# Expert 0's first matrix loaded beside the end of the mixing, in a one-core hybrid decoder layer

## The chip, the cores and the metric

One core of one Trainium2 chip (trn2) runs the whole layer. The metric is the device time of one execution in microseconds (us); less is better. TensorE (PE) does matmuls and transposes into PSUM, VectorE (DVE), ScalarE (ACT) and GpSimd (POOL) work elementwise, and SyncE (SP) issues every transfer from device memory, all on one queue that 16 DMA engines serve.

## The reference, cut to what matters

256 tokens of width 1024, all in float32: a mixing layer (block-sparse causal attention beside a gated linear recurrence, one input and one output projection), cross-attention into 256 memory tokens, and a routed expert layer (4 of 32 experts per token). Each stage is normalised first and added to the residual `h`; a last norm follows.

```python
h = h + jnp.concatenate([moba_o, hg_o], axis=-1) @ w_out[l]
h = h + cross_attention(rmsnorm(h, ln_x_g[l]), mem, ln_mem_g[l], wq_x[l], wkv_x[l], wo_x[l])
logits = (xt @ w_router).astype(jnp.float32) + b_router.astype(jnp.float32)   # xt: third norm of h
top_v, top_i = lax.top_k(logits, TOP_K)
hcat = xb @ w1[e] + b1[e]                    # w1[e]: 1024 x 2048, 8 MiB
...
return act @ w2[e] + b2[e]                   # w2[e]: 1024 x 1024, 4 MiB
```

The 32 experts' matrices are 384 MiB of the bytes that the kernel reads.

## The kernel before, in words

**Dense part.** The weights of all projections come as 68 pieces of 512 KB in a written order (`piece_order`, lines 73 to 80), into a ring of four slots. Counted from 0, pieces 40 to 43 are the first halves of W_O0 and W_O1 (output projection of the mixing), 44 and 45 the first half of X_V1, 46 to 49 the second halves of W_O0 and W_O1, 50 and 51 the second half of X_V1, 52 to 55 X_Q0, 56 to 59 X_Q1 (queries of the cross-attention), 60 to 67 C_O1 and C_O0 (its output projection). A piece is issued by SP (L445) when the piece four before it is split (waits L443 and L444). ACT copies it rounded into `w_hi` (L681), once PE has used the piece four before it; then DVE (L987, first half) and POOL (L621, second half) subtract to get the remainder; then PE multiplies in three passes (L1503).

**The order on each engine is written out by hand**, and an engine works strictly in that order. ACT, around the change: pieces 50, 51, statistics of the second norm, pieces 52, 53, the rounded rows (L688), pieces 54, 55, the kept X_V1 (L823), pieces 56, 57, 58, the kept X_Q0 (`keep_group`, L730, needed by the scores of head 0, L1686), piece 59, a table load, piece 60 (L851), the exponentials of head 0 (`exp_scores`, L833), piece 61. DVE scales those exponentials (`scale_probs`, L1251), and PE turns them (`turn_probs`, L1700) before `more_queries(2)` (piece 58).

**The big loads.** SP's one order of issue: behind pieces 57, 59, 61 and 63 stands one quarter each of expert 0's first matrix (`load_up(0, 0, u)`, L455 by L409, 2 MiB), the first one behind a wait for the first residual (L453). Behind piece 64: a wait for X_Q1 and half of expert 0's second matrix (L458). After the pieces: half of expert 1's second matrix (L463), 8 loads of biases (L468, L469), the other half for expert 0 (L471, waits until every piece is used), the other half for expert 1 (L474, waits for the router's product, L473), then parts of expert 1's first matrix (L476, L481).

**Memory.** `expert_ring` has 12 slots of 1 MiB. Slots 0 to 7 are scratch of the mixing until its last product (`hg_mix_ready`, L1186) and then hold w1 of an expert; `odd_down[:, 3]` is `hnT`, the turned and scaled rows of every norm, the third one included (L974), which the router's matmul reads (L1781). In the loop, `front_ring` (the pieces' ring) is cut into the loop's buffers.

**Router.** DVE finds the 8 greatest logits and their indices (L1295, L1301), casts the indices to float (L1306), compares them with a row of numbers (L1307) and sums (L1312); PE ranks the tokens (L1795 to L1800), DVE makes a one-hot matrix (L1326), PE gathers expert 0's rows (L1813). POOL meanwhile makes the rows' remainders (L634). The biases are split on ACT and DVE in turn (L1354, L892) until `bias_split` is 5.

**Expert loop.** Per expert: 8 units of w1 (L1829), biases, activation, 8 half-units of w2 (L1852), scatter (L1861). SP refills a slot when PE has used it; the first refills are L509 (after unit 1 and 2), L511 (after unit 4), L513 (by L460, after `bias_split`), L514 and L515 (by L409).

Of the kernel before, what the change touches and what calls it, by code (L numbers as in the profile page):

```python
# [11 lines left out]
ALU = mybir.AluOpType  # L12
# [3 lines left out]
P = 128  # L16
D = 1024
KC = D // P
T = 256
TT = T // P  # L20
# [3 lines left out]
GW = 512  # L24
XH, XHD = 4, 256
NE, TOPK = 32, 4
# [5 lines left out]
UNIT = 2048  # L32
PIECE = 2 * GW
RING = 4
# [49 lines left out]
AT = {piece: w for w, piece in enumerate(PIECES)}  # L84
# [7 lines left out]
def build(nc, x, mem, ln_mix_g, w_in, hgrn_lb_logits, hgrn_norm_g, w_out, ln_x_g, ln_mem_g, wq_x,  # L92
          wkv_x, wo_x, ln_moe_g, w_router, b_router, w1, b1, w2, b2, ln_f_g, out):
    ctx = ExitStack()
    with ctx:
        def sb(name, shape, dt=F32):
            return ctx.enter_context(nc.sbuf_tensor(name, shape, dt))
# [31 lines left out]
        hnT = odd_down[:, 3, :].rearrange("p (c t) -> p c t", c=KC)  # L129
# [54 lines left out]
        wr = sb("wr", [P, KC, 64])  # L184
# [4 lines left out]
        elog = sb("elog", [P, TT, NE])  # L189
        top8 = sb("top8", [P, TT, 8])  # L190
        idx8 = sb("idx8", [P, TT, 8], U32)
        idx8f = sb("idx8f", [P, TT, 8])
        sel = sb("sel", [P, TT, NE], BF16)
        before_b = sb("before_b", [P, P], BF16)
        ones_b = sb("ones_b", [P, P], BF16)
# [7 lines left out]
        ring_row = front_ring[:, :, :].rearrange("p u n -> p (u n)")  # L203
# [20 lines left out]
        actT = loop_buf(GW).rearrange("p (q j s) -> p q j s", q=4, j=2)  # L224
        bias_parts = loop_buf(3 * D // 2).bitcast(BF16)
        assert at[0] == 3 * RING * PIECE


        extra_slot = [bias_f[:, 0:UNIT], h[:, :, :].rearrange("p t d -> p (t d)")]
# [20 lines left out]
        ps = ctx.enter_context(nc.psum_tensor("ps", [P, 8, 512], F32))  # L250

        def banks(a, b):
# [30 lines left out]
        hn_turned, hnT_ready = sem("hn_turned"), sem("hnT_ready")  # L283
# [10 lines left out]
        hg_std, hg_mix_ready = sem("hg_std"), sem("hg_mix_ready")  # L294
        mix_turned, mixT_ready = sem("mix_turned"), sem("mixT_ready")
        residual_ready = sem("residual_ready")
        xs_done, xs_max, xs_prob, xs_scaled = sem("xs_done"), sem("xs_max"), sem("xs_prob"), sem("xs_scaled")
        xp_turned, xpT_ready = sem("xp_turned"), sem("xpT_ready")
        xo_done, xo_kept = sem("xo_done"), sem("xo_kept")
        router_done, router_max, router_exp, chosen = (  # L300
            sem("router_done"), sem("router_max"), sem("router_exp"), sem("chosen"))
# [87 lines left out]
        def _(sp):  # L389
# [30 lines left out]
            def load_down(e, odd, v):  # L420
                slots = odd_down[:, 0:4, :] if odd else expert_ring[:, 8:12, :]
                sp.dma_start(slots[:, 2 * v:2 * v + 2, :], down_rows(e)[:, 2 * v:2 * v + 2, :]
                             ).then_inc(odd_loaded[0] if odd else expert_loaded[4], 16)
# [7 lines left out]
            for w, (g, p) in enumerate(PIECES):  # L431
                if w == RING + 1:
                    sp.dma_start(mem_sb, mem[0].rearrange("(t p) d -> p t d", p=P)).then_inc(mem_loaded, 16)
                elif w == 2 * RING:
                    sp.wait_ge(masks_ready, 9)
                    sp.dma_start(wr[:, :, 0:NE], w_router[0].rearrange("(c p) e -> p c e", p=P)).then_inc(router_loaded, 16)
                    sp.dma_start(moe_cols[:, 0:4], ln_moe_g[0, 0:4 * P].rearrange("(p a) -> p a", a=4)).then_inc(gain_loaded, 16)
                    sp.dma_start(moe_cols[:, 4:8].rearrange("p (u a) -> p u a", a=2),
                                 ln_moe_g[0, 4 * P:8 * P].rearrange("(u p a) -> p u a", a=2, p=P)).then_inc(gain_loaded, 16)
                    sp.dma_start(br[:, :], b_router[0].partition_broadcast(P)).then_inc(router_loaded, 16)  # L440
                src, col = group_weights(g)
                if w >= RING:
                    sp.wait_ge(lo_ready[0], w - RING + 1)  # L443
                    sp.wait_ge(lo_ready[1], w - RING + 1)  # L444
                sp.dma_start(raw[:, w % RING, :].rearrange("p (k n) -> p k n", k=2),  # L445
                             src[0, p * 2 * P:(p + 1) * 2 * P, col:col + GW].rearrange("(k p) n -> p k n", p=P)
                             ).then_inc(piece_loaded[w % RING], 16)

                if w == 3 * RING:
                    load_up(1, 1, 0)  # L450
                ahead = w - AT[X_Q1, 0]
                if ahead == 0:
                    sp.wait_ge(residual_ready, 4)  # L453
                if 0 <= ahead < 8 and ahead % 2 == 1:
                    load_up(0, 0, ahead // 2)  # L455
                elif ahead == 8:
                    sp.wait_ge(piece_used, done_count(X_Q1))
                    load_down(0, 0, 0)  # L458
            def load_extra(e, n):
# [6 lines left out]
            for copy in range(4):  # L466
                rows = slice(copy * NE, (copy + 1) * NE)
                sp.dma_start(bias_f[rows, 0:2 * D], b1[0]).then_inc(bias_loaded, 16)  # L468
                sp.dma_start(bias_f[rows, 2 * D:3 * D], b2[0]).then_inc(bias_loaded, 16)  # L469
            sp.wait_ge(piece_used, len(PIECES))  # L470
            load_down(0, 0, 1)  # L471
            sp.wait_ge(xo_done, XH)
            sp.wait_ge(router_done, 1)  # L473
            load_down(1, 1, 1)  # L474
            sp.wait_ge(h_placed, 2)
            load_extra(1, 1)  # L476
            sp.wait_ge(ranked, 1)
# [97 lines left out]
            for t in range(TT):  # L575
                for half in range(2):
                    cols = slice(half * GW, (half + 1) * GW)
# [381 lines left out]
        def _(dve):  # L959
            link = linker(dve, dve_chain)  # L960
# [7 lines left out]
            def norm_gain(norm, n):  # L968

                chunks, cols = split_sources(n)  # L970
                dve.wait_ge(hn_turned, 4 * norm + n + 1)
                g = gains[:, norm, chunks].unsqueeze(2).to_broadcast([P, 4, P])
                src = ps[:, TURN_BANKS[norm][n // 2] + n % 2, :].rearrange("p (c q) -> p c q", c=4)
                nc.vector.tensor_tensor(hnT[:, chunks, cols], src, g, ALU.mult).then_inc(hnT_ready, 1)  # L974

            def rows_lo(pair, n, hi_count):

# [69 lines left out]
            for w in range(8, 11):  # L1047
                if w < 10:
                    for c in (2 * (w - 8), 2 * (w - 8) + 1):
                        cols = slice(c * T, (c + 1) * T)  # L1050
# [39 lines left out]
            for item in order:  # L1090
# [3 lines left out]
                if kind == "proj" and i in (X_K0, X_K1):  # L1094
# [3 lines left out]
                    cols = slice(at8 * P, (at8 + 1) * P)  # L1098
# [13 lines left out]
                elif kind == "level":  # L1112
# [17 lines left out]
                    for half in range(2):  # L1130
                        dve.wait_ge(level_done, 2 * i + half + 1)
                        dst = a_in[:, half * 1024:(half + 1) * 1024]
                        src = banks(2 + 2 * half, 4 + 2 * half).rearrange("p b n -> p (b n)")
                        if i == DIAG:
                            dst, src = (ap.rearrange("p (g t) -> p g t", t=P) for ap in (dst, src))
                        else:
                            dst, src = (ap.rearrange("p (g n two m) -> p g n two m", g=2 * NPAIR, two=2, m=m)[:, :, :, 1, :]
                                        for ap in (dst, src))
                        nc.vector.copy_predicated(dst, mask, src).then_inc(level_kept, 1)
                        dve.wait_ge(level_kept, 2 * i + half + 1)  # L1140
                elif kind == "score":
# [3 lines left out]
                    for t in range(TT):  # L1145
                        cols = slice(0, 128) if t == 0 else slice(128, 384)
# [153 lines left out]
            for t in range(TT):  # L1300
                ins = nc.vector.max_index(idx8[:, t, :], top8[:, t, :], logits[:, t, :])  # L1301
                if t == 0:
                    ins.then_inc(top_found, 1)
            link(ins)
            dve.wait_ge(top_found, 2)
            link(nc.vector.tensor_copy(idx8f[:, :, :], idx8[:, :, :]))  # L1306
            link(nc.vector.tensor_tensor(hits,  # L1307
                                         iota_s[:, 0:NE].unsqueeze(1).unsqueeze(3).to_broadcast([P, TT, NE, TOPK]),
                                         idx8f[:, :, 0:TOPK].unsqueeze(2).to_broadcast([P, TT, NE, TOPK]),
                                         ALU.is_equal))  # L1310
            with nc.allow_low_precision("a sum of at most one 1"):
                nc.vector.tensor_reduce(sel[:, :, :], hits, axis=AX_X, op=ALU.add).then_inc(chosen, 1)  # L1312
# [176 lines left out]
        def _(pe):  # L1489
# [79 lines left out]
            for item in order:  # L1569
                kind, i = item[0], item[1]  # L1570
                if kind == "proj":
                    j = item[2]
# [205 lines left out]
            pe.wait_ge(masks_ready, 9)  # L1778
            for k in range(KC):
                j = k % 2  # L1780
                last = nc.tensor.matmul(ps[64 * j:64 * j + 64, 6, 0:T], wr[:, k, :], hnT[:, k, :],  # L1781
                                        start=(k < 2), stop=(k >= KC - 2))
            last.then_inc(router_done, 1)
            pe.wait_ge(logitsT_ready, 1)
# [258 lines left out]
```

## Time and profile before

| | us |
|---|---|
| median of 3 runs | 1203.16 (1202.89 to 1203.84) |
| the profiled execution, whole | 1203.4 |
| its span, first to last instruction | 1201.7 |
| PE busy / DVE / ACT / POOL | 1126.3 / 387.2 / 255.4 / 119.7 |
| DMA queue of SP, share of 16 engines' span | 89.5% |

The profiled execution is 0.24 us above the median, and 1.7 us of it lie outside the span. All instants below are us from the start of the span. The dense part runs to about 281, the router to about 293, the expert loop to the end.

### The profile page before, as it was taken

How to read it: one execution, taken by the hardware profiler on the slowest of the kernel's cores; microseconds unless marked ns; L12 is line 12 of the kernel's file. 1: busy time of each engine (PE TensorE's matmuls, PEld its weight loads, DVE VectorE, ACT ScalarE, POOL GpSimd, SP SyncE). 2: the span in 40 equal slices, each digit the busy share in tenths (PEclk: the TensorE clock that was granted, in tenths of full speed). 3: DMA queues.
4: the chain of work that ended last, by engine and by line, in shares of the span. 5: the costliest groups of instructions: out<-in, count | busy, mean ns of one | idle time of the engine just before them, and what ended most of it. 6: DMA issues, size and time to landing. Idle time of an engine off the chain costs nothing.

```text
span 1201.7 us, 17699 instructions
## 1 busy us (share of the span) xinstructions
PE 1126.3 (94%) x7074; PEld 570.9 (48%) x7075; DVE 387.2 (32%) x771; ACT 255.4 (21%) x375; POOL 119.7 (10%) x98
## 2 busy tenths in 40 slices
PE   7999999898999999999999999999998899999986
PEld 7978887884333433333333443333333333333332
DVE  7987956536312211121112211111112212111112
ACT  7655445445201100010001100000001101000002
POOL 7442334432000000000000000000000000000000
PEclk9999999999999999999999999999999999999999
DMA  7743344978999999999999999999999999999995
GB/s 260 254 140 106 106 124 144 382 265 315 426 428 430 433 426 428 434 427 435 430 428 432 431 428 432 429 430 433 426 431 426 431 428 432 428 432 430 429 423 238
DMA packets 44781, 444.25 MB, mean 370 GB/s; under 512 B 5532, under 2 KB 5576, under 8 KB 24264
## 3 DMA queue, kind: packets, MB, share of 16 engines
q1 hardware_dynamic: 44744, 443.74, 89.5%
q8 instruction: 26, 0.43, 0.1%
q14 instruction: 11, 0.09, 0.0%
HBM read 442.67 MB, written 1.05 MB: 369 GB/s over the span
## 4 chain that ended last, share of the span: by engine, by line
PE 51%; DMA 35%; DVE 7%; SPq 3%; ACT 2%; issue 1%; DVEq 0%; POOLq 0%; ACTq 0%
DMA expert_ring<-in_w_dram 31%; PE ps L1829 23%; PE ps L1503 11%; PE ps L1852 8%; DMA odd_down<-in_w_dram 3%; SPq L562 2%; PE ps L1861 2%; PE ps L1813 2%; PE ps L1597 1%; DVE w_lo L987 1%; DMA front_ring<-in_wo_x_dram 1%; ACT front_ring L921 1%; PE ps L1837 1%; PE ps L1711 1%; DVE expert_ring L1100 1%
## 5 line engine op out<-in xcount | busy, mean ns | idle before, releaser
L1829 PE MATMUL ps<-expert_ring,front_ring 128*64 128x512 f32 x1264 | 283.3, 602 | 18.0 <-DMA expert_ring<-in_w_dram 17.1
L1829 PEld LDWEIGHTS ps<-expert_ring,front_ring 128*64 128x64 f32 x1264 | 91.8, 139 | 196.0 <-issue 170.9
L1423 DVE TENSOR_SCALAR front_ring<-ps 128x512 f32<-128x512 f32 x32 | 22.1, 691 | 405.2 <-PE ps L1759 405.2
L1829 PE MATMUL ps<-odd_up,front_ring 128*64 128x512 f32 x512 | 118.4, 616 | 12.5 <-DMA odd_up<-in_w_dram 12.2
L1852 PE MATMUL ps<-expert_ring,front_ring 128*64 128x512 f32 x528 | 117.4, 595 | 3.8 <-DMA expert_ring<-in_w_dram 2.1
L621 POOL TENSOR_TENSOR w_lo<-front_ring,w_hi 128x512 fp32r<-128x512 f32 x68 | 102.9, 1518 | 153.4 <-ACT w_hi L681 153.1
L917 ACT ACTIVATE front_ring<-front_ring 128x512 f32<-128x512 f32 x32 | 20.1, 630 | 443.5 <-DVE front_ring L1423 443.5
L1852 PE MATMUL ps<-odd_down,front_ring 128*64 128x512 f32 x496 | 110.1, 595 | 3.0 <-DMA odd_down<-in_w_dram 2.4
L648 POOL TENSOR_TENSOR odd_up<-front_ring,expert_ring 128x512 f32<-128x512 f32 x1 | 1.3, 1264 | 909.4 <-ACT front_ring L955 909.4
L1440 DVE CAST front_ring<-bias_rows 128x64 bf16 (+1 forms) x31 | 6.0, 195 | 236.8 <-PE ps L1852 236.8
L681 ACT ACTIVATE w_hi<-front_ring 128x1024 fp32r<-128x1024 f32 x68 | 71.2, 1055 | 51.7 <-PE ps L1503 42.8
L1829 PEld LDWEIGHTS ps<-odd_up,front_ring 128*64 128x64 f32 x512 | 40.1, 141 | 80.0 <-issue 79.6
L1852 PEld LDWEIGHTS ps<-expert_ring,front_ring 128*64 128x64 f32 x528 | 37.2, 137 | 73.9 <-issue 68.1
L1852 PEld LDWEIGHTS ps<-odd_down,front_ring 128*64 128x64 f32 x496 | 36.4, 137 | 67.2 <-issue 59.1
L1861 PE MATMUL ps<-front_ring 64*128 64x512 f32 x264 | 65.6, 615 | 0.6 <-ACT front_ring L927 0.6
L987 DVE TENSOR_TENSOR w_lo<-front_ring,w_hi 128x512 fp32r<-128x512 f32 x68 | 55.3, 821 | 32.4 <-ACT w_hi L681 32.0
L927 ACT ACTIVATE front_ring<-ps 128x256 f32<-128x256 f32 x32 | 12.3, 384 | 244.7 <-PE ps L1821 244.7
L1813 PEld LDWEIGHTS ps<-front_ring 128*128 128x128 bf16 x1536 | 51.2, 109 | 24.8 <-issue 23.9
L1503 PE MATMUL ps<-A_hi,w_hi 128*128 128x256 f32 x192 | 56.6, 295 | 0.7 <-issue 0.7
L1813 PE MATMUL ps<-front_ring 128*128 128x64 bf16 x1536 | 55.1, 197 | 1.1 <-DVE front_ring L1326 1.1
L1503 PE MATMUL ps<-A_lo,w_hi 128*128 128x256 f32 x192 | 55.8, 291 | 0.0
L1503 PE MATMUL ps<-A_hi,w_lo 128*128 128x256 f32 x192 | 55.7, 290 | 0.0
(251 smaller groups left out, 1325.1 us busy)
## 6 DMA issues: line engine op xcount, KB each, us to landing
expert_ring<-in_w_dram SPq DMA_DIRECT2D x56, 2048.0 KB, 23.2
expert_ring<-in_w_dram SPq DMA_DIRECT2D x26, 4096.0 KB, 32.3
odd_up<-in_w_dram SPq DMA_DIRECT2D x14, 4096.0 KB, 39.6
odd_down<-in_w_dram SPq DMA_DIRECT2D x14, 4096.0 KB, 31.9
h<-in_w_dram SPq DMA_DIRECT2D x16, 1024.0 KB, 40.3
front_ring<-in_w_dram SPq DMA_DIRECT2D x16, 1024.0 KB, 38.3
front_ring<-in_w_in_dram SPq DMA_DIRECT2D x28, 512.0 KB, 4.6
odd_up<-in_w_dram SPq DMA_DIRECT2D x4, 2048.0 KB, 20.3
```

The costliest lines, as they stand in the source:

```text
L562: sp.dma_start(down_slot(odd, v), down_rows(e)[:, v, :]).then_inc(final_down_loaded[odd // 2][v], 16)
L621: nc.gpsimd.tensor_tensor(*weight_lo(w, 1), ALU.subtract).then_inc(lo_ready[1], 1)
L681: nc.scalar.activation(w_hi[:, w % RING, :], raw[:, w % RING, :], ACT.Copy).then_inc(hi_ready, 1)
L917: nc.scalar.activation(sig, glu, ACT.Sigmoid, scale=ALPHA).then_inc(sig_ready, 1)
L927: nc.scalar.activation(sgT, ps[:, 7, 0:T], ACT.Copy).then_inc(sgT_ready, 1)
L987: nc.vector.tensor_tensor(*weight_lo(w, 0), ALU.subtract).then_inc(lo_ready[0], 1)
L1423: nc.vector.tensor_scalar_min(as_banks(glu), h_pair[:, :, :, 0], LIMIT).then_inc(glu_ready, 1)
L1503: last = nc.tensor.matmul(out, stationary[a], moving[b], start=(first and n == 0), stop=(n == 2), skip_group_check=True)
L1813: last = nc.tensor.matmul(ps[:, 6, c * SLOTS:(c + 1) * SLOTS], part[:, t, cols], pick[:, t, :], start=(n == 0), stop=(n == 5))
L1829: last = nc.tensor.matmul(ps[64 * j:64 * j + 64, 4 + c, :], src[:, k, :], by_eights(unit, c, j), start=(k == 0), stop=False)
L1852: last = nc.tensor.matmul(ps[64 * n:64 * n + 64, 6, :], rows[:, kk % 4, kk // 4, :], slot[:, a * D + n * GW:a * D + (n + 1) * GW], start=F ...
L1861: last = nc.tensor.matmul(ps[:, 2 * t + n, :], gate_rows[half, t * P:(t + 1) * P], rows[half, :], start=False, stop=False, skip_group_chec ...
```

## The change

Four things. The quarters of expert 0's first matrix go out behind pieces 50, 52, 54 and 56 instead of 57, 59, 61 and 63, the first behind a wait for `hg_mix_ready` (L1186) instead of the first residual. Half of expert 1's second matrix (L474) goes ahead of the last half of expert 0's (L471), and no longer waits for the router. For that, the rows of the third norm are written to `hnT_moe`, which lies over the loop's buffers `glu`, `lin`, `sig` and `actb`, instead of `hnT`. The indices are compared as they are, without the cast.

```diff
--- before.py
+++ after.py
@@ -189,7 +189,6 @@
         elog = sb("elog", [P, TT, NE])
         top8 = sb("top8", [P, TT, 8])
         idx8 = sb("idx8", [P, TT, 8], U32)
-        idx8f = sb("idx8f", [P, TT, 8])
         sel = sb("sel", [P, TT, NE], BF16)
         before_b = sb("before_b", [P, P], BF16)
         ones_b = sb("ones_b", [P, P], BF16)
@@ -224,6 +223,9 @@
         actT = loop_buf(GW).rearrange("p (q j s) -> p q j s", q=4, j=2)
         bias_parts = loop_buf(3 * D // 2).bitcast(BF16)
         assert at[0] == 3 * RING * PIECE
+
+
+        hnT_moe = ring_row[:, 2 * RING * PIECE - GW:2 * RING * PIECE - GW + UNIT].rearrange("p (c t) -> p c t", c=KC)
 
 
         extra_slot = [bias_f[:, 0:UNIT], h[:, :, :].rearrange("p t d -> p (t d)")]
@@ -448,12 +450,13 @@
 
                 if w == 3 * RING:
                     load_up(1, 1, 0)
-                ahead = w - AT[X_Q1, 0]
+
+                ahead = w - AT[X_V1, 2]
                 if ahead == 0:
-                    sp.wait_ge(residual_ready, 4)
-                if 0 <= ahead < 8 and ahead % 2 == 1:
+                    sp.wait_ge(hg_mix_ready, 1)
+                if 0 <= ahead < 8 and ahead % 2 == 0:
                     load_up(0, 0, ahead // 2)
-                elif ahead == 8:
+                if w == AT[X_Q1, 0] + 8:
                     sp.wait_ge(piece_used, done_count(X_Q1))
                     load_down(0, 0, 0)
             def load_extra(e, n):
@@ -467,11 +470,10 @@
                 rows = slice(copy * NE, (copy + 1) * NE)
                 sp.dma_start(bias_f[rows, 0:2 * D], b1[0]).then_inc(bias_loaded, 16)
                 sp.dma_start(bias_f[rows, 2 * D:3 * D], b2[0]).then_inc(bias_loaded, 16)
+            sp.wait_ge(xo_done, XH)
+            load_down(1, 1, 1)
             sp.wait_ge(piece_used, len(PIECES))
             load_down(0, 0, 1)
-            sp.wait_ge(xo_done, XH)
-            sp.wait_ge(router_done, 1)
-            load_down(1, 1, 1)
             sp.wait_ge(h_placed, 2)
             load_extra(1, 1)
             sp.wait_ge(ranked, 1)
@@ -971,7 +973,8 @@
                 dve.wait_ge(hn_turned, 4 * norm + n + 1)
                 g = gains[:, norm, chunks].unsqueeze(2).to_broadcast([P, 4, P])
                 src = ps[:, TURN_BANKS[norm][n // 2] + n % 2, :].rearrange("p (c q) -> p c q", c=4)
-                nc.vector.tensor_tensor(hnT[:, chunks, cols], src, g, ALU.mult).then_inc(hnT_ready, 1)
+                rows = hnT_moe if norm == 3 else hnT
+                nc.vector.tensor_tensor(rows[:, chunks, cols], src, g, ALU.mult).then_inc(hnT_ready, 1)
 
             def rows_lo(pair, n, hi_count):
 
@@ -1303,10 +1306,9 @@
                     ins.then_inc(top_found, 1)
             link(ins)
             dve.wait_ge(top_found, 2)
-            link(nc.vector.tensor_copy(idx8f[:, :, :], idx8[:, :, :]))
             link(nc.vector.tensor_tensor(hits,
                                          iota_s[:, 0:NE].unsqueeze(1).unsqueeze(3).to_broadcast([P, TT, NE, TOPK]),
-                                         idx8f[:, :, 0:TOPK].unsqueeze(2).to_broadcast([P, TT, NE, TOPK]),
+                                         idx8[:, :, 0:TOPK].unsqueeze(2).to_broadcast([P, TT, NE, TOPK]),
                                          ALU.is_equal))
             with nc.allow_low_precision("a sum of at most one 1"):
                 nc.vector.tensor_reduce(sel[:, :, :], hits, axis=AX_X, op=ALU.add).then_inc(chosen, 1)
@@ -1778,7 +1780,7 @@
             pe.wait_ge(masks_ready, 9)
             for k in range(KC):
                 j = k % 2
-                last = nc.tensor.matmul(ps[64 * j:64 * j + 64, 6, 0:T], wr[:, k, :], hnT[:, k, :],
+                last = nc.tensor.matmul(ps[64 * j:64 * j + 64, 6, 0:T], wr[:, k, :], hnT_moe[:, k, :],
                                         start=(k < 2), stop=(k >= KC - 2))
             last.then_inc(router_done, 1)
             pe.wait_ge(logitsT_ready, 1)
```

## Rows read from the trace of the kernel before

**Rows 1.** Page, part 2: GB/s in 40 equal slices of 30.04 us.

```profile
GB/s 260 254 140 106 106 124 144 382 265 315 426 428 430 433 426 428 434 427 435 430 428 432 431 428 432 429 430 433 426 431 426 431 428 432 428 432 430 429 423 238
```

**Rows 2.** Waits of PE, 160 to 306: total us, times, longest.

```profile
PE ps L1700 <- DVE odd_up L1251: 3.0, 1, 3.0
```

**Rows 3.** Chain of waits, 150 to 440 us: start us, us, what.

```profile
218.52 8.59 DMA front_ring<-in_wo_x_dram
...
235.28 1.12 PE ps L1700 x4
...
236.40 3.92 PE ps L1503 x24
...
242.05 2.87 PE ps L1503 x24
...
244.92 0.44 PE ps L1700 x4
```

**Rows 4.** DMA issues, 218.3 to 219.2 us: KB, us to landing.

```profile
front_ring<-in_wo_x_dram SPq DMA_DIRECT2D x1, 512.0 KB, 12.2
```

**Rows 5.** Window 236:238: length, five engines' busy, PEclk, DMA share, GB/s.

```profile
236.00:238.00 2.00, 2.00 (x11) 2.00 (x10) 1.41 (x5) 1.51 (x5) 0.00 (x0) 0.50 1.09 407
```

**Rows 6.** Timeline of SP: start us, us, what it issued.

```profile
188.89 0.97 SPq L445 DMA_DIRECT2D front_ring<-in_wkv_x_dram  x2
...
203.98 0.37 SPq L445 DMA_DIRECT2D front_ring<-in_wq_x_dram  x1
...
215.84 2.07 SPq L445 DMA_DIRECT2D front_ring<-in_wq_x_dram  x2
```

**Rows 7.** DMA issues at 283.81 and 208.53 us: KB, us to landing.

```profile
odd_down<-in_w_dram SPq DMA_DIRECT2D x1, 2048.0 KB, 7.1
...
front_ring<-in_wq_x_dram SPq DMA_DIRECT2D x1, 512.0 KB, 4.2
```

**Rows 8.** Timelines of ACT, PE and DVE, 205 to 232 us.

```profile
205.55 2.00 ACT L681 ACTIVATE w_hi<-front_ring 128x1024 fp32r<-128x1024 f32 x2
...
222.67 1.06 ACT L681 ACTIVATE w_hi<-front_ring 128x1024 fp32r<-128x1024 f32 x1 [4.22 <-DMA front_ring<-in_wq_x_dram]
...
223.63 1.01 ACT L730 ACTIVATE odd_down<-ps 128x1024 f32<-128x1024 f32 x1
...
225.77 1.89 PE L1686 MATMUL ps<-odd_down 128*128 128x256 f32 x8
...
228.42 0.17 DVE L1244 TENSOR_SCALAR nmx<-mx 128x2 f32<-128x2 f32 x1
...
230.83 1.06 ACT L681 ACTIVATE w_hi<-front_ring 128x1024 fp32r<-128x1024 f32 x1 [3.73 <-issue]
```

**Rows 9.** Timelines of DVE and POOL around the router's comparison.

```profile
285.96 1.54 DVE L1306 CAST idx8f<-idx 128x16 f32<-128x16 uint32 x1
...
287.54 0.43 DVE L1307 TENSOR_TENSOR odd_up<-iota_s,idx8f 128x256 f32<-128x256 f32 x1
...
285.35 2.12 POOL L634 TENSOR_TENSOR front_ring<-odd_up,front_ring 128x1024 bf16<-128x1024 f32 x1
```

**Rows 10.** Timelines of DVE and POOL, 215 to 218 us.

```profile
215.74 1.78 DVE L987 TENSOR_TENSOR w_lo<-front_ring,w_hi 128x512 fp32r<-128x512 f32 x1
...
217.44 0.68 DVE L987 TENSOR_TENSOR w_lo<-front_ring,w_hi 128x512 fp32r<-128x512 f32 x1
...
215.65 1.32 POOL L621 TENSOR_TENSOR w_lo<-front_ring,w_hi 128x512 fp32r<-128x512 f32 x1 [0.38 <-ACT w_hi L681]
```

**Rows 11.** SP's timeline at 300.58 us; that transfer's time to landing.

```profile
300.58 0.33 SPq L511 DMA_DIRECT2D expert_ring<-in_w_dram  x1
...
expert_ring<-in_w_dram SPq DMA_DIRECT2D x1, 2048.0 KB, 9.2
```

**Rows 12.** Chain of waits: expert 0's gather, and the next one.

```profile
289.86 2.74 PE ps L1813 x48
...
337.13 1.61 PE ps L1813 x48
```

## The prediction

> **What bounds the kernel now.** First the page's slices: after a dense part at 106 to 382 GB/s the transfers run at 423 to 435 GB/s in every slice from the eleventh to the last but one [rows 1]. The reader sees a full queue from 300 us at the latest to the end of the expert loop. Such a loop ends a fixed time after its queue became full, so the change is worth as much as it moves that moment earlier; nothing inside the loop needs to be costed. Second, therefore, what stands before it: PE waits there hardly at all, but for one stop of 3.0 us in front of the first turning of the cross-attention's probabilities [rows 2]. Third, the chain of waits at that stop: it goes back to a 512 KB piece of the output projection, issued at 218.52 [rows 3], that takes 12.2 us to land [rows 4], because two quarters of expert 0's matrix stand ahead of it in the one queue. When PE starts again, its granted clock is 0.50 for a whole window (1.2 in place of 2.4 GHz), after the idle time [rows 5]. So the stop costs more than its 3.0 us.
>
> **Part 1, the four quarters go out earlier.** Removed: the stop. 3.0 us of idle time [rows 2]; the 24 matmuls of the next piece take 3.92 in place of 2.87, 1.05 lost to the clock; the four turns 1.12 in place of 0.44, 0.68 lost [rows 3]. Sum 4.7 us, all on PE's path, on which the same view names no other stop of that size.
>
> What must hold for this: the quarters may not make other pieces late. I walk the queue with two prices. A transfer behind another takes its bytes at the 430 GB/s of the full queue [rows 1]: 4.9 us for 2,048 KB, 1.25 us for 512 KB (estimates from that row). A transfer alone takes 7.1 and 4.2 us from issue to landing [rows 7]. Quarters one and two go out behind the pieces issued at 188.89 and two pieces later [rows 6]. Landings: piece 50 at 193.1, quarter one 198.0, pieces 51 and 52 at 199.2 and 200.5, quarter two 205.4, piece 53 at 206.6. ACT splits 52 and 53 from 205.55 on, two in 2.00 [rows 8], so it asks for 53 at 206.55: nothing lost. Piece 54, issued at 203.98 [rows 6], lands at 208.2 as before; then quarter three 213.1, pieces 55 and 56 at 214.3 and 215.6, quarter four 220.5, piece 57 at 221.7, piece 58, issued at 215.84 [rows 6], at 223.0. Pieces 55 and 57 come later to ACT than now, and behind them in its order stand the kept X_V1 and piece 58. But ACT stood waiting for piece 58 until 222.67 anyway [rows 8]. It now splits 57 from 221.7 and 58 from 223.0, and keeps X_Q0 until about 225.1, in place of 224.6; the scores that need it start at 225.77 [rows 8]. The cover is thus 0.6 us, the thinnest of the walk; if it is gone, PE stands idle at L1686 in place of L1700. PE's need for 55 and 57 themselves comes later than that.
>
> From there the gain appears. Piece 60 lands at 225.5 in place of 230.7. ACT is free at 227.1 (230.83 less its 3.73 idle) [rows 8], now 0.5 later, splits 60 until 228.7 and starts the exponentials, whose maximum is there at 228.6 [rows 8]. That is 3.1 us earlier than now, against 3.0 of idle time to be removed. What is late next is the scaling on DVE, which POOL's half of piece 60 holds up by some tenths; I take 0 and keep 1 us as its bound. The SP wait for `hg_mix_ready` stands behind piece 50 and is long past at 188.89, since that product comes before the second half of the mixing output; behind it on SP stands piece 51 alone. The extra 0.46 us of issue of a quarter delays one piece each time, and none is asked for that soon.
>
> **Part 2, the cast is removed.** The cast of 16 elements takes 1.54 us; it starts at 285.96, while a POOL instruction runs from 285.35 to 287.47, and ends at 287.50 [rows 9]. So most of it is a wait for POOL. The compare behind it would then start in the same place. Does it wait too? It has two operands in SBUF, like the subtraction at 215.74, which takes 1.78 in place of 0.68 beside a POOL instruction that began 0.09 earlier, and ends 0.55 after POOL's end at 216.97 [rows 10]. By that row the compare (0.43) ends at 287.47 + 0.43 - 0.13 = 287.77, against 287.97 now: 0.2 us gained. The other end is the full 1.54 plus the 0.04 between, 1.6 us. I take 0.2, as the subtraction is the nearest row. Reading integers beside floats may cost or save something that no row shows; I take nothing, within 0.2 either way.
>
> The Trainium skill (SBUF — State Buffer, Who interferes with whom) says that a DVE instruction with two SBUF inputs contends with a GpSimd instruction that reads SBUF, and that the loser is blocked for the whole instruction. By the duration in the cast's row alone the sum would be 1.4 us greater; by the rule it is the sum below, and the subtraction's row agrees with the rule.
>
> **Part 3, half of expert 1's second matrix goes ahead of the router.** It leaves the stretch in which the queue fills. Now it is issued at 283.81, and what follows it queues up: the refill issued at 300.58 takes 9.2 us [rows 11] where one alone takes 7.1 [rows 7]. Without those 2 MiB the queue is idle before each of the next loads (they are issued as PE frees slots), so this refill lands 2.1 us earlier, and all later ones queue behind it. Gain 2.1 us, not the 4.9 of its bytes, since the queue may not run ahead of PE's frees. At its new place, behind the biases, the queue is otherwise empty for 5 us; the half that waits for the last piece is not delayed. Moving the third norm's rows to another buffer costs the same DVE instructions, nothing.
>
> **Sum.** 4.7 + 0.2 + 2.1 = 7.0 us, all of them ahead of the full queue. From the profiled execution, 1203.4 - 7.0 = 1196.4; it stands 0.24 above the median of the runs, so 1196.2 for the median. One unknown is the clock behind the router: expert 0's gather takes 2.74 where the next takes 1.61 [rows 12], again after idle time; that time stays almost as long, so I keep it, with 1.1 us in the range.
>
> **Rivals.** (a) The compare runs beside POOL: 1.4 us more, 1194.8. For it: the compare's inputs are broadcasts of few elements; against: rows 10. Chance 0.1. (b) The queue pushes the pieces back a little more than I walked, and the stop at L1700 becomes a stop as long at L1686, clock included: part 1 gives 0, and 2.3 are left: 1200.9. For it: the cover of 0.6 us. Against: ACT now takes piece 58 at the same time as I have it later. Chance 0.08. (c) Slower: each quarter costs its 7.1 us even in the queue. Then piece 58 lands some 9 us later, ACT keeps X_Q0 at 234 and PE's scores start 8.8 us late, with 1.7 for the clock, of which the old stop's 4.7 come back: part 1 loses 5.8, less 2.3 of the others, 1206.7. It decides from about 6.4 us a quarter on, where the lateness eats the 7.0. Against it: 430 GB/s in a full queue [rows 1]. Chance 0.03. (d) The early quarters do nothing for the end because the wait only moves within the router stage, whose own chain is not freed by earlier rows: 0 to 2 us gained, 1201 to 1203. Against: all router work hangs on PE's last dense matmul. Chance 0.04; 0.01 is left for what I overlooked.
>
> The Trainium skill (SBUF — State Buffer, A bandwidth-pool intuition that's wrong) gives about 358 GB/s between HBM and a core; a quarter would then take 5.9 us, an estimate, and the sum would shrink to about 2 us. The 430 GB/s here speak against it.
>
> **How the numbers follow.** My forecast, 7.0 us, has 0.74, with the clock behind the router and the 1 us at the scaling inside it. The range reaches down to (a) with the 1.1 us of the clock, 1193.6, and up over a half-lost part 1 (2.3 us less and 0.7 for the scaling) to 1199.3; it leaves out (b), (c), (d) and the rest, 0.16. A difference under 0.2% (2.4 us) can't be told from none here. Faster by more: the forecast, (a) and the better half of (b), 0.88. Within 0.2%: the rest of (b), and (d), 0.08. Slower: (c) and what I overlooked, 0.04.
>
> **What the changed profile would show.** PE without a wait at L1700 and no 0.50 clock in 230 to 240; the pieces of the output projection landing within 5 us; the cast gone and the compare lasting 1.5 to 2 us, ending with POOL; the router's product some 4.7 us earlier; the first full refill (L511) landing in about 7 us; the loop's rate unchanged. I am wrong if PE waits at L1686 or before X_Q0, if the compare takes 0.4 us beside POOL, or if the loop's end moves by less than its beginning.

## The result, and the profile after

| | us |
|---|---|
| before, median of 9 runs | 1203.16 (1201.99 to 1205.83) |
| after, median of 9 runs | 1200.28 (1198.05 to 1201.64) |
| ratio of the two | 0.9972, 95% interval 0.9964 to 0.9980 |
| profiled execution of after, whole / span | 1198.9 / 1197.2 |

The change is worth 3.4 us by the ratio (1.0 in either direction), 2.9 by the medians. I had forecast 7.0, and the median lies above the upper end of the range. The sign was right and the size twice too large.

The span of the profiled execution is 4.5 us shorter than that of before. Not all of that belongs to the change. The chain of waits of before, in order of time (start us, us, what), has these two marks ahead of and behind the dense stretch:

```profile
186.66 13.66 PE ps L1503 x60
...
281.78 1.97 PE ps L1781 x16
```

The same view of after, where L1503 is L1505, L1686 is L1688, L1700 is L1702, L1781 is L1783, L1307 is L1309 and L1813 is L1815:

```profile
185.46 13.66 PE ps L1505 x60
...
213.89 9.53 DMA front_ring<-in_wq_x_dram
...
224.41 1.02 ACT odd_down L732
...
225.47 1.99 PE ps L1688 x8
...
232.07 0.44 PE ps L1702 x4
232.51 2.87 PE ps L1505 x24
...
276.83 1.97 PE ps L1783 x16
...
281.02 1.80 DVE odd_up L1309
...
284.70 1.68 PE ps L1815 x48
```

Four things are to be read in it. First, the x60 group of matmuls starts 1.20 us earlier, ahead of anything that the change touches: executions whose code is the same up to there differ by as much (185.15 in g1, 186.53 in f3, two of the runs below). So the dense stretch, from this group to the router's first matmul, took 281.78 - 186.66 = 95.12 before and takes 276.83 - 185.46 = 91.37 now: **3.75 us gained, not 4.7**, and Part 1 alone gains 3.6 there (run e1 below). Second, the four turns take 0.44 and the piece behind them 2.87, where they took 1.12 and 3.92 [rows 3]: the stop is gone and its half clock with it. Third, a new step stands in the chain: piece 58 (issued at 213.89), the kept X_Q0 on ACT, then the scores. Fourth, the compare takes 1.80, where the cast and the compare ran from 285.96 to 287.97 [rows 9]: 0.2 gained.

The waits of PE from 160 to 306 us (engine, line, what it waited for: total us, times, longest) no longer name the turns [rows 2], and name the scores instead:

```profile
PE ps L1688 <- ACT odd_down L732: 0.4, 1, 0.4
```

Why, is seen in ACT's timeline of after: it stands waiting for pieces 53, 57 and 58.

```profile
206.77 1.06 ACT L683 ACTIVATE w_hi<-front_ring 128x1024 fp32r<-128x1024 f32 x1 [1.38 <-DMA front_ring<-in_wq_x_dram]
...
221.92 1.06 ACT L683 ACTIVATE w_hi<-front_ring 128x1024 fp32r<-128x1024 f32 x1 [4.65 <-DMA front_ring<-in_wq_x_dram]
223.45 1.06 ACT L683 ACTIVATE w_hi<-front_ring 128x1024 fp32r<-128x1024 f32 x1 [0.47 <-DMA front_ring<-in_wq_x_dram]
```

Piece 53 is split at 206.77 instead of 205.4, when ACT was ready. My walk had it landing at 206.6 less the 1.2 of this execution, 205.4. The window of after that holds the quarters (length, busy time of five engines, granted clock, DMA share, GB/s) tells most of why the walk ran early: the full queue moved 405 GB/s there, not the 430 of the loop. From the landing of piece 50 to that of piece 53 it was 395, which makes 1.2 of the 1.4 us; the rest is piece 50's own landing.

```profile
192.00:224.00 32.00, 30.93 (x197) 27.52 (x196) 18.09 (x25) 15.64 (x27) 14.20 (x9) 1.00 1.01 405
```

Now the loop. Its slices of GB/s in after are as full as in [rows 1], from the eleventh on; in the windows 400 to 1100 us both kernels move 430 GB/s.

```profile
GB/s 263 245 154 102 106 124 304 276 243 341 430 430 428 431 428 428 430 432 428 431 430 429 429 431 434 426 427 431 427 431 429 432 428 434 429 431 429 429 422 230
```

What came between the router and the loop is in the windows of after at the place where the queue fills:

```profile
280.00:282.00 2.00, 1.74 (x4) 0.43 (x3) 1.90 (x8) 0.44 (x1) 1.92 (x2) 1.00 0.06 25
282.00:284.00 2.00, 0.29 (x5) 0.19 (x5) 1.72 (x5) 0.50 (x3) 0.53 (x1) 1.00 0.62 143
...
288.00:294.00 6.00, 6.00 (x32) 2.07 (x30) 3.17 (x2) 2.76 (x1) 0.00 (x0) 1.00 1.04 374
294.00:300.00 6.00, 6.00 (x32) 2.07 (x30) 3.45 (x7) 3.29 (x2) 0.00 (x0) 1.00 0.92 347
```

The half that went out early leaves a hole in the queue between 280 and 284, worth 3 us at 430 GB/s, and the 12 us from 288 on run at 374 and 347 GB/s. (430 - 374 + 430 - 347) x 6 us is 0.83 MB, 1.9 us at 430. The refill L511 of before is L513 here, issued at 294.57. It was to land in 7.1 us, and its row of DMA issues (KB, us to landing) says 11.0, against 9.2 before [rows 11] (and 10.3 in the run of Part 1 alone, so not all of the 11.0 is Part 3's):

```profile
expert_ring<-in_w_dram SPq DMA_DIRECT2D x1, 2048.0 KB, 11.0
```

SP's issue behind `bias_split` moves from 305.70 to 299.48, 6.2 us; the end moves 4.5. So 1.7 us were given back after that issue. Among the 6.2 is 1.06 of the clock: expert 0's gather takes 1.68 here and took 2.74 [rows 12].

### The profile page after: what moved, and what is told of

It reads as the page before. It is cut to its first block, busy times and chain, and to the rows that moved or that the text cites. A ratio compares the mean times of both kernels' runs of the same rounds, so it can differ in the third digit from the quotient of the medians.

```text
span 1197.2 us, 17697 instructions
## 1 busy us (share of the span) xinstructions
PE 1123.5 (94%) x7074; PEld 565.1 (47%) x7075; DVE 386.6 (32%) x770; ACT 255.5 (21%) x375; POOL 119.4 (10%) x98
## 4 chain that ended last, share of the span: by engine, by line
PE 50%; DMA 34%; DVE 8%; SPq 3%; ACT 2%; issue 1%; POOL 1%; POOLq 0%; ACTq 0%; DVEq 0%
DMA odd_up<-in_w_dram 25%; PE ps L1831 25%; DMA expert_ring<-in_w_dram 8%; PE ps L1505 8%; PE ps L1854 8%; SPq L564 2%; PE ps L1863 2%; PE ps L1815 2%; DVE w_lo L990 1%; PE ps L1599 1%; DMA front_ring<-in_wq_x_dram 1%; ACT front_ring L923 1%; PE ps L1839 1%; PE ps L1688 1%; PE ps L1713 1%
## 5 line engine op out<-in xcount | busy, mean ns | idle before, releaser
L1815 PEld LDWEIGHTS ps<-front_ring 128*128 128x128 bf16 x1536 | 50.3, 108 | 25.8 <-issue 25.8
L1505 PE MATMUL ps<-A_hi,w_hi 128*128 128x256 f32 x192 | 55.2, 287 | 1.3 <-issue 1.0
L1815 PE MATMUL ps<-front_ring 128*128 128x64 bf16 x1536 | 54.2, 196 | 2.0 <-DVE front_ring L1328 1.1
L1505 PE MATMUL ps<-A_lo,w_hi 128*128 128x256 f32 x192 | 54.3, 283 | 0.0
L1505 PE MATMUL ps<-A_hi,w_lo 128*128 128x256 f32 x192 | 54.3, 283 | 0.0
```

Of the source, the lines that this page charges most:

```text
L1505: last = nc.tensor.matmul(out, stationary[a], moving[b], start=(first and n == 0), stop=(n == 2), skip_group_check=True)
L1815: last = nc.tensor.matmul(ps[:, 6, c * SLOTS:(c + 1) * SLOTS], part[:, t, cols], pick[:, t, :], start=(n == 0), stop=(n == 5))
```

## The experiments

Theory A: the gain is Part 1's alone, short by what pieces 53 and 58 lose, and Part 3 is worth nothing, since behind the router the refills wait for PE and the queue with little in it moves slowly. Theory B: Part 3 gave its 2.1, and the quarters cost more. All times are against the kernel before on the same chip (its median was 1202.72 for the e runs, 1203.57 for the f runs, 1202.89 for the g runs), so medians of different letters are not to be compared; us worked out as (1 - ratio) x 1203.

| run | what of the change | median | ratio (95%) | us gained |
|---|---|---|---|---|
| e1_quarters | Part 1 | 1199.92 | 0.9977 (0.9968 to 0.9985) | 2.8 |
| e2_cast | Part 2 | 1202.77, one run | | |
| e3_down | Part 3 | 1202.49 | 0.9998 (0.9989 to 1.0007) | 0.2 |
| e4_no_down | Parts 1 and 2 | 1198.83 | 0.9962 (0.9949 to 0.9975) | 4.6 |
| f4_change_again | all | 1199.42 | 0.9966 (0.9952 to 0.9979) | 4.1 |
| f1_quarters_earlier | Parts 1 and 2, other places | 1199.64 | 0.9968 (0.9956 to 0.9980) | 3.8 |
| g3_none_ahead | Parts 1 and 2, other places | 1198.86 | 0.9965 (0.9953 to 0.9977) | 4.2 |
| f2_down_behind | as f1, half moved otherwise | 1200.21 | 0.9971 (0.9962 to 0.9981) | 3.5 |
| f3_down_behind_alone | half moved otherwise | 1204.64 | 1.0008 (0.9999 to 1.0017) | -1.0 |
| g1_down_later | the half later | 1206.15 | 1.0025 (1.0017 to 1.0034) | -3.0 |

**Part 1 alone.**

```diff
-                ahead = w - AT[X_Q1, 0]
+                ahead = w - AT[X_V1, 2]
                 if ahead == 0:
-                    sp.wait_ge(residual_ready, 4)
+                    sp.wait_ge(hg_mix_ready, 1)
-                if 0 <= ahead < 8 and ahead % 2 == 1:
+                if 0 <= ahead < 8 and ahead % 2 == 0:
                     load_up(0, 0, ahead // 2)
...
```

> Part 1 alone on the kernel before. Theory A (the prediction's part 3 failed: behind the router the queue runs nearly empty once the 2 MiB are gone, and each load then moves slower, so part 3 gives 0 or costs up to 1.7 us, while the quarters give about 4): 3.5 to 5 us faster than before. Theory B (part 3 gives its 2.1 us and the shortfall lies in the quarters): under 2.5 us faster. In the profile, both: no wait of PE at L1700, one of at most 1 us at L1686.

2.8 us, with 1.8 and 3.8 as the interval's ends: between the ranges of the two theories, so the time decides for neither. In its chain of waits the dense stretch is 276.68 - 185.15 = 91.53, 3.6 gained; the scores wait 0.5. Its profiled execution took 1198.45, 1.5 below the median. There is no half clock behind the router in this execution either (gather 1.68), yet SP's queue moved 437 and 396 GB/s from 282 to 294, and the end is 5.0 us earlier in span, 1.5 of them ahead of the x60 group: what the dense stretch gave, without the 1.06 of the gather. The windows of e1 in that place:

```profile
282.00:288.00 6.00, 2.45 (x57) 1.98 (x59) 4.79 (x16) 3.19 (x3) 0.38 (x1) 1.00 1.03 437
288.00:294.00 6.00, 6.00 (x31) 2.06 (x29) 3.17 (x2) 2.76 (x1) 0.00 (x0) 1.00 0.96 396
```

**Part 2 alone.**

```diff
-            link(nc.vector.tensor_copy(idx8f[:, :, :], idx8[:, :, :]))
...
-                                         idx8f[:, :, 0:TOPK].unsqueeze(2).to_broadcast([P, TT, NE, TOPK]),
+                                         idx8[:, :, 0:TOPK].unsqueeze(2).to_broadcast([P, TT, NE, TOPK]),
```

> Part 2 alone on the kernel before, one look. By the prediction's forecast the compare starts where the cast started, lasts about 1.8 us and ends 0.3 us after POOL's second remainder, 0.2 us earlier in the chain. By rival (a) it lasts 0.43 us beside POOL and the chain is 1.6 us shorter.

The compare starts at 285.77 and takes 1.81, and the stop at the turns is there with 3.2 us. As time it can't be told from before.

**Part 3 alone.**

```diff
-            sp.wait_ge(piece_used, len(PIECES))
-            load_down(0, 0, 1)
             sp.wait_ge(xo_done, XH)
-            sp.wait_ge(router_done, 1)
             load_down(1, 1, 1)
+            sp.wait_ge(piece_used, len(PIECES))
+            load_down(0, 0, 1)
...
+                rows = hnT_moe if norm == 3 else hnT
```

> Part 3 alone on the kernel before: the half of expert 1's second matrix ahead of the router, third norm's rows in the loop's buffers. Theory A: within 1 us of before, either way; the refill issued after unit 4 (L511) lands no less than 9 us after its issue. Theory B: about 2 us faster, that refill landing in about 7 us.

0.2 us, between -0.8 and 1.3. Part 3's 2.1 are not there. Windows of e3:

```profile
282.00:288.00 6.00, 3.25 (x19) 1.39 (x15) 4.28 (x14) 2.71 (x5) 4.19 (x2) 1.00 0.58 201
288.00:294.00 6.00, 4.48 (x56) 3.24 (x58) 4.05 (x11) 2.64 (x1) 0.00 (x0) 0.72 1.00 397
294.00:300.00 6.00, 6.00 (x30) 2.08 (x28) 3.17 (x2) 2.76 (x1) 0.00 (x0) 1.00 0.92 313
```

The 2 MB moved ahead leave a hole here, and behind it the queue runs at 397 and 313 GB/s. The refill that was to land in 7.1 us takes 9.3. SP's timeline and the DMA issues of e3 (KB, us to landing) show where that went: two 1 MB refills of L511 (L509 of before), issued just ahead, stand in front of this one.

```profile
294.22 2.04 SPq L511 DMA_DIRECT2D expert_ring<-in_w_dram  x2
299.37 0.33 SPq L513 DMA_DIRECT2D expert_ring<-in_w_dram  x1
```
```profile
expert_ring<-in_w_dram SPq DMA_DIRECT2D x2, 1024.0 KB, 7.4
...
expert_ring<-in_w_dram SPq DMA_DIRECT2D x1, 2048.0 KB, 9.3
```

They land at 301.26 and 303.70, both after the third was issued at 299.37. The first took 7.0 us; 1 MB of `h`, issued in the same run into an empty queue at 285.52, took 5.2. The second follows it 2.4 us later and the third another 5.0, about what the full rate gives (4.9).

**The change with the old order of the half** (Parts 1 and 2).

```diff
-            sp.wait_ge(xo_done, XH)
-            load_down(1, 1, 1)
             sp.wait_ge(piece_used, len(PIECES))
             load_down(0, 0, 1)
+            sp.wait_ge(xo_done, XH)
+            sp.wait_ge(router_done, 1)
+            load_down(1, 1, 1)
```

> The changed kernel with part 3's order of loads undone (half of expert 1's second matrix again behind the router). Theory A: as fast as the changed kernel or up to 1.5 us faster than it, 3.5 to 5 us faster than before. Theory B: 2 us slower than the changed kernel, about 1 us faster than before.

4.6 us, 3.0 to 6.1: no less than the whole change. Theory B falls with this run and the one before it. That e1, which lacks only the compare's 0.2, gave 2.8 tells how little these times resolve. Its profiled execution took 1201.39, 2.6 above the median, with a granted clock of 0.50 and 0.60 in the windows 286 to 288 and 288 to 294.

**The quarters still earlier.** In the kernel before they stand, counted from 0, behind pieces 57, 59, 61 and 63 (the text on record has each of these four one higher), in the change behind 50, 52, 54 and 56.

```diff
-                ahead = w - AT[X_Q1, 0]
-                if ahead == 0:
-                    sp.wait_ge(residual_ready, 4)
-                if 0 <= ahead < 8 and ahead % 2 == 1:
-                    load_up(0, 0, ahead // 2)
-                elif ahead == 8:
+                behind = [AT[W_O1, 2], AT[W_O1, 3], AT[X_Q0, 0], AT[X_Q0, 1]]
+                if w == behind[0]:
+                    sp.wait_ge(hg_mix_ready, 1)
+                if w in behind:
+                    load_up(0, 0, behind.index(w))
+                if w == AT[X_Q1, 0] + 8:
```

with the integer compare of Part 2.

> Before with the integer compare and the four quarters loaded earlier than in the change: behind pieces 48, 49, 52 and 53 instead of 58, 60, 62, 64; the order of the down half stays that of before. Theory A (the missing 1.0 us of Part 1 is piece 53 landing late behind a quarter and the wait of 0.4 at the head scores): piece 53 lands by 205.5, the wait at the head scores is under 0.1, and the stretch from the x60 group of matmuls to the router's first matmul is 94.5 to 95.1 less 4.4, about 90.5; the run is 4 to 5 us faster than before. Theory B (four quarters in this part of the queue cost 1 us wherever they stand): the stretch stays at 91.4 and the run is 3 to 3.5 us faster, as with the change's places.

Theory A missed here. The wait at the scores is gone, but piece 53 lands at 207.06, later still, because the quarter behind piece 52 stands ahead of it in a queue that was full from 184 on:

```profile
207.06 1.06 ACT L682 ACTIVATE w_hi<-front_ring 128x1024 fp32r<-128x1024 f32 x1 [2.22 <-DMA front_ring<-in_wq_x_dram]
```

PE then waits 0.9 us for the low rows (`A_lo`). The stretch, about 91.5, gains what it gained in the change. Either piece 53 is the cause and this was a bad place, or quarters cost 1 us anywhere. The next run tells these apart.

**No quarter ahead of piece 53.**

```diff
-                behind = [AT[W_O1, 2], AT[W_O1, 3], AT[X_Q0, 0], AT[X_Q0, 1]]
+                behind = [AT[W_O1, 2], AT[W_O1, 3], AT[X_Q0, 1], AT[X_Q0, 2]]
```

> As the run with quarters behind pieces 48, 49, 52 and 53 (integer compare, old order of the down half), but behind 48, 49, 53 and 54, so that no quarter stands right ahead of piece 53. Theory A (the 1.0 us that Part 1 fell short is piece 53, late behind a quarter): piece 53 lands by 203, no wait for it on ScalarE at 204 to 208 and none of PE for the low rows, the stretch from the x60 group of matmuls to the router's first is 90.3 to 90.8 instead of 91.4 in the change (95.12 before), and the run is 4 to 5 us faster than before. Theory B (the quarters cost about 1 us wherever they stand): the stretch is 91.2 or more, and the run 3 to 4 us faster, as the others.

The chain of waits of this run, whose line numbers are nearly those of before:

```profile
185.14 13.66 PE ps L1503 x60
...
202.62 3.06 PE ps L1503 x12
205.68 1.75 PE ps L1495 x16
207.42 17.13 PE ps L1503 x132
224.55 1.73 PE ps L1686 x8
...
275.64 1.97 PE ps L1781 x16
```

From 202 to 226 the chain is PE alone, with no transfer and no ACT in it, and the stretch is 90.50: 4.62 us gained, as theory A had it. So the 4.7 of the stop is the right price. Between f1 and this run only the two later quarters moved by one piece, so in f1 the missing 1 us is piece 53. In the change the wait that the view names is the one of 0.4 at the scores, behind piece 58, and PE stood still for less than 0.1 at the low rows; here neither is left, so this run doesn't divide the change's loss between the two pieces. The time, 4.2 us (2.8 to 5.7), doesn't set this version apart from the change's 3.4 and 4.1: a gain of 0.9 in the stretch is below what these runs resolve. In this execution the granted clock fell to half behind the router (0.69 and 0.74 as means of the windows 282 to 288 and 288 to 294; gather 2.29), so part of the gain may have been spent there: the end of this execution is 3.6 us earlier in span, 1.5 of them ahead of the x60 group.

**The half behind expert 0's, so that the queue is not empty during the router**, with the quarters of f1, and alone on top of the kernel before:

```diff
             sp.wait_ge(xo_done, XH)
-            sp.wait_ge(router_done, 1)
             load_down(1, 1, 1)
...
+                rows = hnT_moe if norm == 3 else hnT
```

> The change with the quarters behind pieces 48, 49, 52 and 53, and with the half of expert 1's second matrix not ahead of expert 0's but behind it, without the wait for the router, so that the queue has a load to move while the router runs. Theory A (what counts behind the router is that the queue never empties; a load that meets an emptied queue moves slower): the two slices of 2 us in which the queue of the change stands at 25 and 143 GB/s fill up to over 350, and the run is 1 to 2 us faster than the same quarters with the old order (3 to 4.5 us faster than before becomes 5 to 6.5). Theory B (bytes moved ahead are lost again, since the refills are held by the matmuls that free their buffers): same as with the old order within 0.5 us.

> Before with the third norm's rows in the loop's buffer and the half of expert 1's second matrix loaded behind expert 0's without the router wait; quarters, cast and compare as in before. Theory A (an emptied queue costs): 1 to 2 us faster than before, where the change's own order gave nothing. Theory B (bytes moved ahead are lost again): within 0.5 us of before.

3.5 us where the same quarters with the old order gave 3.8; and -1.0 us alone (-2.0 to 0.1). Theory A's form of these expectations, that filling the hole is what counts, fell: the hole was filled, and nothing came of it. The run alone shows where the bytes went, since all engines but the queue do the same as before. Windows of before, then of f3:

```profile
282.00:288.00 6.00, 4.16 (x24) 1.99 (x20) 4.43 (x12) 3.34 (x3) 4.25 (x2) 1.00 0.74 276
288.00:294.00 6.00, 3.56 (x57) 3.06 (x59) 3.80 (x14) 3.19 (x3) 0.00 (x0) 0.72 1.00 426
294.00:300.00 6.00, 6.00 (x32) 2.07 (x30) 3.17 (x2) 2.76 (x1) 0.00 (x0) 1.00 1.01 427
300.00:306.00 6.00, 6.00 (x32) 2.07 (x30) 3.66 (x7) 3.07 (x2) 0.00 (x0) 1.00 1.03 427
306.00:312.00 6.00, 5.61 (x69) 2.90 (x65) 4.03 (x11) 1.61 (x2) 0.00 (x0) 1.00 0.99 395
```
```profile
282.00:288.00 6.00, 3.98 (x24) 1.86 (x20) 4.43 (x13) 3.18 (x3) 4.25 (x2) 1.00 1.01 430
288.00:294.00 6.00, 3.72 (x57) 3.13 (x59) 3.81 (x14) 3.19 (x3) 0.00 (x0) 0.72 0.98 335
294.00:300.00 6.00, 6.00 (x30) 2.08 (x28) 3.17 (x2) 2.76 (x1) 0.00 (x0) 1.00 0.99 356
300.00:306.00 6.00, 6.00 (x30) 2.08 (x28) 3.50 (x7) 3.23 (x2) 0.00 (x0) 1.00 0.98 367
306.00:312.00 6.00, 5.45 (x68) 2.89 (x65) 4.18 (x11) 1.45 (x2) 0.00 (x0) 1.00 1.00 404
```

f3 is ahead by (430 - 276) x 6 us = 0.92 MB at 288, and loses (91 + 71 + 60 - 9) x 6 us = 1.28 MB until 312. The balance of -0.36 MB is 0.8 us at 430, beside the run's -1.0, whose interval just reaches zero. The DMA share stands near 1 in both kernels from 288 on: the engines were not idle in f3, their packets took longer. And SP handed out no more. Its timeline in f3:

```profile
295.26 2.04 SPq L511 DMA_DIRECT2D expert_ring<-in_w_dram  x2
300.41 0.33 SPq L513 DMA_DIRECT2D expert_ring<-in_w_dram  x1
305.53 0.33 SPq L463 DMA_DIRECT2D front_ring<-in_w_dram  x1
```

These go out as PE frees the slots and the biases are split, at 295.43, 300.58 and 305.70 in the kernel before, so at the same times. 2 MB every 5.1 us is just about what the queue moves. A queue that ran ahead at the full rate would soon have had nothing to do until the next slot was free: an estimate, since in f3 it didn't come to that; the lower rate took the lead first.

**The half later.**

```diff
             sp.wait_ge(xo_done, XH)
-            sp.wait_ge(router_done, 1)
-            load_down(1, 1, 1)
             sp.wait_ge(h_placed, 2)
             load_extra(1, 1)
...
                 sp.wait_ge(rest_ready[t], 2)
+            sp.wait_ge(router_done, 1)
+            load_down(1, 1, 1)
             load_up(1, 1, 1)
```

> Before with one move in the other direction: the half of expert 1's second matrix goes out behind the ranking, right ahead of the load that is issued at 288.80, instead of at the router's end at 283.81; nothing else. At 289 the queue has then moved 2 MB less, 4.9 us at 430 GB/s. Theory A (the queue is full from here on in the kernel before, so bytes moved later are lost for good, while bytes moved earlier only run into refills that PE has not freed yet): 4 to 5 us slower. Theory B (the place of this load doesn't count in either direction, since the refills behind it are released by PE): within 1 us of before.

3.0 us slower, 2.0 to 4.1. My 4.9 took no account of the load of `h`, which goes out in between and fills the queue in the place of the half. The chain and SP's timeline of g1 have the first load behind the router 285.08 - 280.09 = 4.99 us after the router's matmul; before it was 283.81 - 281.78 = 2.03 after it. The difference, 2.96, agrees with the measured 3.0.

```profile
280.09 1.97 PE ps L1781 x16
```
```profile
285.08 0.35 SPq L460 DMA_DIRECT2D h<-in_w_dram  x1
287.10 0.33 SPq L422 DMA_DIRECT2D odd_down<-in_w_dram  x1
```

So the kernel before stands at a corner: the half later costs what it delays the queue, the half earlier brings nothing.

**The change once more**, with no edit.

> The change itself, beside the others on the same chip: 3 to 3.5 us faster than before, by its first measurement (ratio 0.9972). Theory A puts it within 0.5 us of the quarters and the compare alone, since the moved half gives nothing.

4.1 us, 2.5 to 5.8. Its profile differs from that of after in one thing worth seeing. The windows of f4 and the gather in its chain:

```profile
282.00:284.00 2.00, 0.43 (x6) 0.19 (x5) 1.84 (x3) 0.05 (x1) 0.97 (x1) 1.00 0.50 94
284.00:286.00 2.00, 0.91 (x20) 0.89 (x18) 1.67 (x9) 2.00 (x3) 0.00 (x0) 0.59 0.89 360
```
```profile
285.15 2.74 PE ps L1815 x48
```

The same kernel, with PE as idle ahead of the gather as in after, has the half clock (0.59 as the mean of the second window) here and the full one there.

## Why the prediction missed

- **The bound** was read rightly in its main part: the rate of the loop, from 400 to 1100 us, is 430 GB/s in every kernel, and the half later moved the start of the loads behind the router by 2.96 and the end by 3.0. But "the change is worth as much as it moves that moment earlier" failed between 282 and 312 us, where a queue that was busy earlier ended no earlier: in f3 it moved 430 GB/s from 282 to 288, where before's moved 276, and nothing was gained. Of the signs of being wrong two came: PE waited at the scores, and the end moved by less (4.5) than its beginning (6.2).
- **Part 3 is the step that failed, 2.1 us in the sum and about 0 measured** (0.2 alone; the whole change gains 4.1 beside 4.6 for Parts 1 and 2 without it). I put the refill's 9.2 us (the L511 of before) down to the half, and took the difference from the 7.1 of a load alone as gained, because "without those 2 MiB the queue is idle before each of the next loads". It was not idle: in the run of Part 3, without those 2 MiB, the refill took 9.3, since two 1 MB refills were still under way when it went out, and the first of these took 7.0 where 1 MB alone took 5.2. What the half had put ahead was given back before the loop. Counted in the packets of the traces, after had moved 1.6 MB more by 282 us than e1, which leaves the half where it was, and by 300 us no more than e1; both had the full clock. In after and e3 a part went in the hole itself, and in after, e3 and f3 a part in windows of 313 to 374 GB/s behind 288 us, where the kernel before moved 426 and 427.
- **Part 1 was mis-sized, 4.7 in the sum and 3.75 measured.** The price of the stop was right: with no quarter ahead of piece 53 the stretch gains 4.62. "Nothing lost" at piece 53 was wrong, and the cover of 0.6 us at the scores was gone, in the main for one cause: the walk took 430 GB/s where the queue moved 405, and was 1.4 us early by piece 53 and 1.6 by piece 58. Of the 1 us that is missing, 0.4 is the wait at the scores; the rest of it stands in no wait that the view names. Rival (b) put the new stop at this place; it came, at 0.4 us instead of 3.
- **Part 2** is as forecast, 0.2. POOL's pair of instructions ends at 278.20 + 4.33 = 282.53 in after, and the compare at 282.81, 0.28 behind it:

```profile
278.20 4.33 POOL L636 TENSOR_TENSOR front_ring<-odd_up,front_ring 128x1024 bf16<-128x1024 f32 x2 [1.23 <-ACT front_ring L883]
```

The Trainium skill (SBUF — State Buffer, Who interferes with whom) has such an instruction blocked until the other engine is done; the trace agrees. Rival (a), the compare running beside POOL, did not occur.

- **The clock behind the router** I kept at half, with 1.1 us in the range. It was full in after and half in f4, so the change doesn't decide it. Where it was full, in e1, the end gained no more than the dense stretch did (3.5 of span behind the x60 group, beside 3.6).
- **Rival (c)**, quarters at 7.1 each in the queue, is excluded by the 405 GB/s, at which a quarter takes 5.2. Rival (d), that earlier rows free nothing in the router stage, had 0 to 2 us; the change's 3.4 (2.4 to 4.3) excludes it, and expert 0's gather starts 5.2 us earlier (284.70, before 289.86). Both rates of the queue are above the 358 GB/s that the Trainium skill (SBUF — State Buffer, A bandwidth-pool intuition that's wrong) gives to one core, half of a stack's 716; the measurements decide.

The sum with the measured terms is 3.75 + 0.2 + 0 = 3.95, against 3.4 (2.4 to 4.3) and 4.1 (2.5 to 5.8) for the change in its two measurements. No kernel of this study is shown to be faster than the change; the one with no quarter ahead of piece 53 has the better stretch and the same time.

**Open** is why packets take longer there. The same engines ran beside the queue in before and in f3, so it isn't their doing. That the queue had little in it, as theory A has it, is not shown: from 300 to 306 us f3 had on average 2.3 loads issued and not yet landed, before 2.1, and f3 moved 367 GB/s, before 427. Nor is it bound to the moved half. The run without Part 3 (e4), in an execution with the clock at 0.60 in the window ahead, has this one:

```profile
294.00:300.00 6.00, 6.00 (x30) 2.00 (x28) 4.14 (x7) 2.58 (x2) 0.00 (x0) 1.00 0.94 340
```

## What to carry to other kernels

Ahead of a loop that is bound by transfers, ask of each load not when it could go, but whether the queue would stay full behind it: moved earlier it gains only what the later loads, released by other engines, can follow. And price a load as one alone only if nothing that was issued ahead of it is still under way. A queue that is walked needs the rate of the very stretch it stands in, and a cover of a few tenths over ten transfers is no cover. Look which transfer stands right behind a long one, and put the long one behind what is asked for next.

## What the runs showed of the hardware that was not expected

- A queue with a DMA share of 0.98 to 1.00 moved 335 to 367 GB/s in f3 and 426 to 427 in before, in the same three windows (288 to 306 us), with the same work on all engines, one profile each: the busy share doesn't tell the rate.
- The same kernel in two executions had the half clock behind the router once and not the other time, with PE busy 0.43 and 0.29 us of the 2 us from 282 to 284, ahead of the gather.
- In the dense stretch a full queue moved 405 GB/s, in the loop 430.
